# Latent attention on transposed raw x, the values' product between the first heads, and halves given back in the second mixture pair's gate

### What is the reference?

```python
hs = rms_norm_2(x, kv_in_norm);  ckv = hs @ w_dkv               # 256 + 64 columns
c_kv = rms_norm_2(ckv[..., :256], kv_norm)
k_rope = apply_rope(ckv[..., 256:], cos, sin)
k_nope, v = c_kv @ w_uk, c_kv @ w_uv                            # 8 heads of 128
cq = rms_norm_2(rms_norm_2(x, attn_norm) @ wq_down, q_norm)     # 384 columns
q = cq @ wq_up                                                  # 8 heads of 128 + 64, the 64 turned by apply_rope
p = softmax(mask((q_nope @ k_nope.T + q_rope @ k_rope.T) * ATTN_SCALE))
x = x + (p @ v) @ wo
# before and after it, a mixture of 32 experts, 2 of them for each row:
x = x + sum_over_chosen(gate * (silu(h @ w_gate[e]) * (h @ w_up[e])) @ w_down[e])
```

### What does the change do?

The normalization ahead of the latent attention is taken apart. TensorE transposes x as it stands; ScalarE and VectorE multiply the transposes by the gains, and the rows' factors `rstd` are applied later: in the squares of the latent rows and where `ckv`, `kr2` and `cq` are written. The transposes of the latent rows go between the two tiles of the query product. The product with `w_uv` moves from ahead of the query products to between the scores of heads 0 and 1 and their transposes, as do its copies on VectorE. In the last turn of the head loop the product with the values comes ahead of the projection, and head 7 writes to bank 0. In the mixtures the two gate places of the second pair are loaded again by halves, the first half after chunk 3 of that gate. Counters are adjusted to these; lines that only do that are partly left out.

```diff
@@ -517,7 +517,8 @@
                     last.then_inc(E("at_s_ps"), 1)
-                if between:
+                late_between = kind == "ml" and i == 9
+                if between and not late_between:
@@ -532,13 +533,17 @@
                     n = h // per_evac
-                    if h % per_evac == 0 and n >= o_banks:
+                    if late_between:
+                        pe.wait_ge(E("at_sc"), first_head(kind) + 8)
+                    elif h % per_evac == 0 and n >= o_banks:
...
                                      stop=True).then_inc(E("at_o_ps"), 1)
+                if late_between:
+                    between(i)
@@ -1334,39 +1339,68 @@
             units.load(view(units.slot()[:, 0:2 * D], 2, D), w_uk.rearrange("(c p) n -> p c n", p=P))
-            units.load(view(units.slot()[:, 0:2 * D], 2, D), w_uv.rearrange("(c p) n -> p c n", p=P))
...
                            wq_up[0].rearrange("(c p) n -> p c n", p=P)[:, :, n * 768:(n + 1) * 768])
+            units.load(view(units.slot()[:, 0:2 * D], 2, D), w_uv.rearrange("(c p) n -> p c n", p=P))
...
                 units.load(view(units.slot(), 4, D), wo_m[0].rearrange("(c p) n -> p c n", p=P)[:, 4 * n:4 * n + 4, :])
...
+        def latent_act(act, link):
+            name, values = X_DONE[6]
+            for t, n in sorted(values, key=values.get):
+                act.wait_ge(E(name), values[t, n])
+                half = slice(n * BANK, (n + 1) * BANK)
+                link(nc.scalar.activation(hs[:, t, half], x[:, t, half], ACT.Square, accum_out=ss[:, t, n:n + 1]))
+                if n == 0:
+                    link(nc.scalar.activation(ms_part[:, t:t + 1], ss[:, t, 0:1], ACT.Copy, bias=EPS, scale=1.0 / D))
+                else:
+                    nc.scalar.activation(ms[:, t:t + 1], ss[:, t, 1:2], ACT.Identity, bias=ms_part[:, t:t + 1],
+                                         scale=1.0 / D).then_inc(E("n_ms"), 1)
+            g = G("g_attn")
+            for b in range(4):
+                act.wait_ge(E("n_xd"), D_BANKS[6] + b + 1)
+                for c in range(4):
+                    j, t = 4 * (b % 2) + c, b // 2
+                    last = nc.scalar.activation(xnT[:, j, t * P:(t + 1) * P], bank(b)[:, c * P:(c + 1) * P], ACT.Copy, scale=g[:, j:j + 1])
+                last.then_inc(E("n_xa"), 1)
+        def latent_dve(dve):
+            g = G("g_kvin")
+            for b in range(4):
+                j, t = 4 * (b % 2), b // 2
+                dve.wait_ge(E("n_tr"), 4 * 6 + b + 1)
+                nc.vector.tensor_tensor(xkvT[:, j:j + 4, t * P:(t + 1) * P], bank(b, 4, P), spread(g[:, j:j + 4], 4, P),
+                                        ALU.mult).then_inc(E("n_xd"), 1)
...
                 for c in range(DC):
-                    if t == 0 and c % 2 == 0:
-                        norm_bank(pe, 6, c // 2)
+                    if c % 4 == 0:
+                        norm_bank(pe, 6, 2 * t + c // 4)
...
             units.n += 1
-            norm_done(pe, 6)
...
             for t in range(NT):
-                last = rows_of(bank(6 + t)[:, 0:Q_RANK], tile_of(xnT, t), lambda c: w[:, c, :], DC)
-                last.then_inc(E("ml_lat_ps"), 1)
+                pe.wait_ge(E("n_xa"), A_BANKS[6] + 2 * t + 2)
+                rows_of(bank(6 + t)[:, 0:Q_RANK], tile_of(xnT, t), lambda c: w[:, c, :], DC).then_inc(E("ml_lat_ps"), 1)
+                if t == 0:
+                    pe.wait_ge(E("ml_lat"), NT)
+                    pe.wait_ge(E("ml_kr"), NT)
+                    for u in range(NT):
+                        for c in range(2):
+                            nc.tensor.transpose(bank(0)[:, c * S + u * P:c * S + (u + 1) * P], ckv[:, u, c * P:(c + 1) * P], ident)
+                        last = nc.tensor.transpose(bank(1)[:, u * P:(u + 1) * P], kr2[:, u, :], ident)
+                    last.then_inc(E("ml_t_ps"), 1)
             units.n += 1
-            pe.wait_ge(E("ml_lat"), NT)
-            pe.wait_ge(E("ml_kr"), NT)
-            for t in range(NT):
-                for c in range(2):
-                    nc.tensor.transpose(bank(0)[:, c * S + t * P:c * S + (t + 1) * P], ckv[:, t, c * P:(c + 1) * P], ident)
-                last = nc.tensor.transpose(bank(1)[:, t * P:(t + 1) * P], kr2[:, t, :], ident)
-            last.then_inc(E("ml_t_ps"), 1)
@@ -1384,14 +1418,6 @@
             last.then_inc(E("ml_t_ps"), 1)
-            units.wait()
-            w = view(units.slot()[:, 0:2 * D], 2, D)
-            for t in range(NT):
-                for n in range(2):
-                    last = rows_of(bank(4 + 2 * t + n), tile_of(ckvT, t), lambda c: w[:, c, n * BANK:(n + 1) * BANK], 2)
-                    last.then_inc(E("ml_v_ps"), 1)
-            units.n += 1
-            pe.wait_ge(E("ml_v"), 2)
@@ -1422,7 +1448,23 @@
             pe.wait_ge(E("ml_qn"), 4)
-            pe.wait_ge(E("ml_v"), 4)
+            def values(t):
+                units.wait()
+                w = view(units.slot()[:, 0:2 * D], 2, D)
+                for n in range(2):
+                    rows_of(bank(4 + 2 * t + n), tile_of(ckvT, t), lambda c: w[:, c, n * BANK:(n + 1) * BANK], 2).then_inc(E("ml_v_ps"), 1)
+                units.n += t
+            def between(i):
+                if i < NT:
+                    values(i)
+                elif i == NT:
+                    pe.wait_ge(E("ml_v"), 2 * NT)
+                else:
+                    project(i - 3)
@@ -1445,8 +1487,7 @@
                     last.then_inc(E("q_used"), 1)
...
-            heads_pe(pe, "ml", score, lambda h, t: m_v[:, t, h * M_V:(h + 1) * M_V], lambda h: bank(3)[:, 0:S], 1,
-                     lambda i: project(i - 3) if i >= 3 else None)
+            heads_pe(pe, "ml", score, lambda h, t: m_v[:, t, h * M_V:(h + 1) * M_V], lambda h: bank(O_BANK[h])[:, 0:S], 1, between)
@@ -1457,12 +1498,17 @@
             return units.slot(h // 4)[:, h % 4 * QUARTER:(h % 4 + 1) * QUARTER]
...
+        O_BANK = (3,) * (M_HEADS - 1) + (0,)
...
                 h = i - 2
+                if h == 0:
+                    act.wait_ge(E("ml_v_ps"), 4)
+                    act.sem_inc(used, 1)
@@ -1475,7 +1521,9 @@
                         act.sem_inc(used, 1)
-                    link(nc.scalar.activation(m_sq[:, 0:n], bank(first + t)[:, 0:n], ACT.Square, accum_out=hss[:, t, j:j + 1]))
+                    act.wait_ge(E("n_rstd"), NT * 6 + t + 1)
+                    link(nc.scalar.activation(m_sq[:, 0:n], bank(first + t)[:, 0:n], ACT.Square, scale=rstd[:, t:t + 1],
+                                              accum_out=hss[:, t, j:j + 1]))
@@ -1527,20 +1573,18 @@
                 dve.wait_ge(E("ml_rstd"), t + 1)
-                nc.vector.tensor_scalar(ckv[:, t, 0:KV_RANK], bank(4 + t)[:, 0:KV_RANK], hrstd[:, t, 0:1], None,
-                                        ALU.mult).then_inc(E("ml_lat"), 1)
+                dve.wait_ge(E("n_rstd"), NT * 6 + t + 1)
+                nc.vector.tensor_scalar(ckv[:, t, 0:KV_RANK], bank(4 + t)[:, 0:KV_RANK], hrstd[:, t, 0:1], rstd[:, t:t + 1],
+                                        ALU.mult, ALU.mult).then_inc(E("ml_lat"), 1)
...
                                t, 1))
-                nc.vector.tensor_copy(kr2[:, t, M_ROPE:], kr2[:, t, 0:M_ROPE]).then_inc(E("ml_kr"), 1)
+                nc.vector.tensor_scalar(kr2[:, t, M_ROPE:], kr2[:, t, 0:M_ROPE], rstd[:, t:t + 1], None, ALU.mult)
+                nc.vector.tensor_scalar(kr2[:, t, 0:M_ROPE], kr2[:, t, 0:M_ROPE], rstd[:, t:t + 1], None, ALU.mult).then_inc(E("ml_kr"), 1)
...
                 dve.wait_ge(E("ml_rstd"), NT + t + 1)
-                nc.vector.tensor_scalar(cq[:, t, :], bank(6 + t)[:, 0:Q_RANK], hrstd[:, t, 1:2], None,
-                                        ALU.mult).then_inc(E("ml_lat"), 1)
-            for t in range(NT):
-                for n in range(2):
-                    dve.wait_ge(E("ml_v_ps"), 2 * t + n + 1)
-                    nc.vector.tensor_copy(m_v[:, t, n * BANK:(n + 1) * BANK], bank(4 + 2 * t + n)).then_inc(E("ml_v"), 1)
+                nc.vector.tensor_scalar(cq[:, t, :], bank(6 + t)[:, 0:Q_RANK], hrstd[:, t, 1:2], rstd[:, t:t + 1],
+                                        ALU.mult, ALU.mult).then_inc(E("ml_lat"), 1)
@@ -1563,10 +1607,14 @@
             def output(i):
...
+                if i < NT:
+                    for n in range(2):
+                        dve.wait_ge(E("ml_v_ps"), 2 * i + n + 1)
+                        nc.vector.tensor_copy(m_v[:, i, n * BANK:(n + 1) * BANK], bank(4 + 2 * i + n)).then_inc(E("ml_v"), 1)
...
                     dve.wait_ge(E("at_o"), 4 + h + 1)
-                    nc.vector.tensor_tensor(m_aT[1][:, h % 2, :], bank(3)[:, 0:S], m_aT[0][:, h % 2, :].bitcast(F32),
+                    nc.vector.tensor_tensor(m_aT[1][:, h % 2, :], bank(O_BANK[h])[:, 0:S], m_aT[0][:, h % 2, :].bitcast(F32),
@@ -1812,7 +1860,7 @@
                 nc.tensor.matmul(bank(COMBINE[n][t]), wT[:, token], lo[:, :], start=False, stop=True).then_inc(q["c_ps"], 1)
...
```

(35 more changed lines are left out.)

### What did one profiled run look like?

How to read it: one execution, slowest core, us unless ns; L and a number is a source line. 1 busy time by engine, 2 the same in 40 slices (tenths; PEclk the granted TensorE clock), 3 DMA queues, 4 the chain that set the end, 5 groups by cost and what they waited for, 6 DMA issues and landing times.

```text
span 1818.4 us, 23425 instructions
## 1 busy us (share of the span) xinstructions
PE 1728.0 (95%) x9572; PEld 1132.9 (62%) x9572; DVE 860.0 (47%) x1508; ACT 489.2 (27%) x750; POOL 20.8 (1%) x31
## 2 busy tenths in 40 slices
PE   6988999899998999899999999998899999999997
PEld 5867999897778999754444444336674444444443
DVE  3567777674657777542332332232452332332323
ACT  4445444434345444310000000012341010010001
POOL 0100000000000000000000000000000000000000
PEclk9999999999999999999999999999899999999999
DMA  9524655665434654879999999996359999999995
GB/s 371 173 70 139 208 171 199 202 178 193 168 116 140 208 198 175 306 311 412 425 425 426 426 425 425 425 418 244 129 212 393 422 424 425 425 425 427 426 423 222
DMA packets 115993, 542.39 MB, mean 298 GB/s; under 512 B 5560, under 2 KB 51776, under 8 KB 88384
## 3 DMA queue, kind: packets, MB, share of 16 engines
q1 hardware_dynamic: 115328, 538.73, 75.2%
q10 hardware_dynamic: 576, 2.41, 0.4%
HBM read 540.07 MB, written 1.05 MB: 298 GB/s over the span
## 4 chain that ended last, share of the span: by engine, by line
PE 87%; DMA 5%; DVE 4%; ACT 2%; issue 1%; SPq 1%; POOL 0%; DVEq 0%; ACTq 0%
PE PS L1830 22%; PE PS L633 12%; PE PS L634 12%; PE PS L635 11%; PE PS L1858 11%; PE PS L1784 6%; DMA work<-w_up 4%; PE PS L497 2%; PE PS L1812 2%; PE PS L1813 1%; SPq L1942 1%; PE PS L1844 1%; DMA ring<-even_w_in 1%; DVE e_w_lo L666 1%; ACT hs L412 1%
## 5 line engine op out<-in xcount | busy, mean ns | idle before, releaser
L1830 PE MATMUL PS<-ring,work 128*64 128x512 f32 x1152 | 281.4, 596 | 2.6 <-DMA ring<-w_up 2.6
L1917 DVE SCALAR_TENSOR_TENSOR work<-PS,small,work 128x512 f32<-128x512 f32 x32 | 24.0, 751 | 405.4 <-PE PS L1830 405.4
L1830 PE MATMUL PS<-work 128*64 128x512 f32 x656 | 203.6, 592 | 0.0
L1830 PEld LDWEIGHTS PS<-ring,work 128*64 128x64 f32 x1152 | 91.9, 138 | 167.5 <-issue 167.2
L1858 PE MATMUL PS<-ring,work 128*64 128x512 f32 x576 | 160.2, 598 | 1.6 <-ACT work L1883 1.6
L1784 PEld LDWEIGHTS PS<-work,hs 128*128 128x128 f32 x1024 | 118.2, 194 | 27.5 <-issue 24.3
L1784 PE MATMUL PS<-work,hs 128*128 128x128 f32 x1024 | 124.3, 280 | 2.7 <-DVE work L1767 2.7
L1858 PE MATMUL PS<-work 128*64 128x512 f32 x368 | 124.3, 598 | 0.0
L1830 PEld LDWEIGHTS PS<-work 128*64 128x64 f32 x656 | 66.3, 137 | 92.0 <-issue 92.0
L1883 ACT ACTIVATE work<-PS 128x512 f32<-128x512 f32 x32 | 19.1, 598 | 335.6 <-PE PS L1844 335.6
L1099 DVE TENSOR_TENSOR r_w_lo<-ring,r_w_hi 128x1024 fp32r<-128x1024 f32 x64 | 78.2, 1224 | 63.3 <-ACT r_w_hi L1092 62.1
(11 more groups left out here) (325 smaller groups left out, 3409.7 us busy)
## 6 DMA issues: line engine op xcount, KB each, us to landing
ring<-w_gate SPq DMA_DIRECT2D x32, 2048.0 KB, 27.7
ring<-w_down SPq DMA_DIRECT2D x32, 2048.0 KB, 26.1
ring<-w_up SPq DMA_DIRECT2D x28, 2048.0 KB, 24.9
ring<-ffn_w_up SPq DMA_DIRECT2D x22, 2048.0 KB, 8.7
work<-w_gate SPq DMA_DIRECT2D x18, 2048.0 KB, 28.6
work<-w_down SPq DMA_DIRECT2D x16, 2048.0 KB, 18.7
work<-w_up SPq DMA_DIRECT2D x14, 2048.0 KB, 22.2
ring<-ffn_w_down SPq DMA_DIRECT2D x22, 1024.0 KB, 6.1
```

The source lines that it names most:

```text
L1830: last = nc.tensor.matmul(PS[CAP * e:CAP * (e + 1), what, :], xg[:, c, CAP * e:CAP * (e + 1)], chunk_of(w[e], c), start=(c == 0), stop=(c ...
```

### How long did it take before?

| what | value |
|---|---|
| time, median of 3 runs | 1822.56 us (1819.97 to 1823.04) |
| the profiled execution: its time, its span | 1820.24 us, 1818.4 us |
| granted TensorE clock, mean | 0.981 of full speed |
| TensorE busy with matrix products | 1728.0 us, 95% |
| VectorE busy | 860.0 us, 47% |
| ScalarE busy | 489.2 us, 27% |
| memory traffic | 542.39 MB, mean 298 GB/s |
| first mixture, latent attention, second mixture end at about | 1226, 1348, 1807 us |

### What happened to the run time?

Run time stayed within half a per cent, down by 0.24%.

The changed kernel takes 1819.29 us (median of 20 runs, 1814.08 to 1824.63), the kernel before 1823.01 us in 20 runs beside it: a ratio of 0.9976, 95% interval 0.9966 to 0.9986. That is 2.6 to 6.2 us less, where 13.7 us was forecast. The profiled execution of the changed kernel took 1822.15 us (span 1820.4 us), a longer run than the median; so stretches are compared here, not spans.

A forecast was written before the change was run, and what follows sets the result against it. TensorE was taken to set the end, from the first mixture's last sum to the second router. 6.5 - 0.6 + 1.9 - 1.0 + 3.0 + 1.4 + 2.5 = 13.7 us gained, giving 1809 us, range 1802 to 1816.

The forecast's parts named there:

- 6.5 us for transposing x as it stands: Latent attention's input, after the first mixture: transposes no longer wait for normalized x, so the latent product starts 6.5 us earlier.
- halving of the transposes' time: Sixteen transposes of x ahead of the latent product: about 0.22 us each, half speed, become full speed, about 1.8 us together.
- The values' product: Eight 128x512 products, about 3.4 us, leave the product stage: 1.9 us gained, about 1 us lost before the second head's probabilities.
- The clock: First heads of the attention: the granted clock no longer drops, 3.0 us gained.
- The last turn: Last heads: of three 0.93 us waits for m_aT_lo the last two mostly go, 1.4 us gained.
- The transposes of the latent rows: Six transposes, until now in the shadow of ScalarE's squares, lie between the query tiles: 0.6 us lost.
- The halves: Mixtures: earlier half loads close a gap of about 1.5 us in each weight stream, 2.5 us gained for both.
- A clock that stays low for more heads: Attention heads: would make the kernel slower; size not in the text given, chance of any slower result 0.03.

### Why the gain was 3.7 us and not 13.7 us

**The main cause.** The forecast took 6.5 us for transposing x as it stands in place of the normalized x, because the transposes had waited 5.6 us "for" VectorE's normalized x. That step failed. Two things ended close together in that gap: the normalized x, and TensorE's own jump over the section for further rounds behind the first mixture (entered only if an expert has more rows than fit, which never happens here). The change took the first away and the second held the transposes for the same 5.6 us. With this section left out of the changed kernel the gap was 0.53 us, the latent product started 6.4 us earlier, and the kernel took 0.9931 of the kernel before (0.9905 to 0.9957) where the changed kernel takes 0.9976. The forecast's halving of the transposes' time came true there: at a granted clock of 0.52 (1231 to 1234.5 us) the sixteen took 3.54 us in the kernel before, and at 1.00 (1227 to 1229 us) they took 2.04 us in the changed kernel without the section, against the forecast's 1.8 us. With the same section left out of the kernel before, the stretch from the last sums of the first mixture to the second router shrank by 0.8 us. The 6.5 us need both: the latent product came 10.35 us after those sums began, 8.7 us with the section alone gone, 10.2 us with raw x alone, and 3.8 us with both.

**What in the section costs it.** Waiting for the flag and loading the count ahead of the last pair of experts took 0.55 us off the gap. With flag, load and branch kept and nearly all of the jumped-over instructions left out, the gap was 0.53 us again and the ratio 0.9922 (0.9897 to 0.9948). So the long jump costs about 5 us. The traces show a fetch of instructions in that time: in all six kernels with the long jump a packet of 16 KB in the instruction queue moved in the gap, and TensorE's transposes started 1.47 to 1.49 us after it had landed (1.74 us in the one execution with a gap of 7.2 us, which had two such packets); in the three kernels with the section left out or cut short none landed in the gap. In the changed kernel the 5.6 us are 3.1 us until the packet starts, 1.0 us in which it moves and 1.5 us until the transposes start. So in the kernel before, too, the jump ended last: the first tile of the normalized x was ready at 1229.24 us, and the transposes started at 1231.06 us, 1.47 us after the packet. The short jump showed no packet in the gap and an idle time of 0.53 us, which the wait for x ended; the long one showed a packet and an idle time of 5.05 to 7.2 us.

**The time ahead of the fetch.** The DMA engines were full with weights at that time: 412 GB/s and a busy share of 1.02 from 1226 to 1236 us in the changed kernel, 409 GB/s and 1.04 from 1224 to 1234 us in the kernel before. TensorE's jump over the same section behind the second mixture, where no weights moved, left it idle for 3.2 us only in the changed kernel: there the packet started 0.3 us after the last product's end (1807.83 to 1808.09 us), moved for 1.4 us, and the next product came 1.5 us after it. So what differs is the time ahead of the packet, 3.1 us against 0.3. That the weights cause the difference is the author's estimate from these two places and was not shown: no run took the weights away, and the packet itself moved in 1.0 us beside them and in 1.4 us without them.

**The values' product.** The forecast gave 1.9 us for taking the product with `w_uv` out of the product stage, less 1 us in the heads. Its size was wrong: a float32 product of 128x512 is two records in the trace, which start 0.43 us apart (16 records in 7.03 us from 1263.20 us on), not one, so the eight products take 6.8 us and not 3.4. Taking them out gave 5.3 us (6.8 less the wait for ScalarE's eviction of `cqT`, 1.3 us, which was foreseen as 1.5, and a small rest), and the first heads grew by 5.0 us. With the product put back the stretch from the first mixture's last sums to the second router grew by 0.6 us: the move is worth about half a microsecond.

**The clock.** The 3.0 us of the sum stand for a granted clock that no longer drops in the first heads; no run shows them. In the kernel before it was 0.50 from 1299 to 1303 us and 1.00 from 1311 to 1317 us, and there the cycle of one head took 10.5 us (1299.42 to 1309.90) and the next 5.8 us. In the changed kernel it dropped again: granted clock 0.62 from 1288 to 1291 us, during the first half of the values' product, and 0.50 from 1306 to 1309 us, in the fourth head's scores and the first projection, after an idle time ahead of the second head's transposes that had grown from 1.96 to 2.71 us. The head cycle at low clock took 9.0 us in place of 10.5 us, and the first half of the product gave those 1.5 us back (5.15 us against the second half's 3.7 us). The idle time grew because of VectorE's order: in both kernels it computes a part of the projection's weights (1.2 us) ahead of the third head's softmax; before, that part ended 0.1 us after TensorE's third scores (1297.58 against 1297.46 us), and now it ends 0.8 us after them (1301.04 against 1300.22 us).

**The last turn** of the head loop, with the last head's product with the values ahead of the projection, was forecast at 1.4 us and brought 1.9 to 2.1 us: with the old order put back the three waits of 0.93 us returned, and the changed kernel has one. It is the largest part of what the traces show of the gain.

**The transposes of the latent rows** between the two tiles of the query product cost 0.75 us, near the 0.6 us of the forecast: from the start of the product with `w_dkv` to that of the product with `w_uk` it took 21.09 us before and 21.84 us now. They gained nothing ahead either, since ScalarE evicts them only after its squares of the second query tile: the wait for that grew from 1.33 to 2.08 us.

**The halves**, the gate places of the second pair loaded again in two steps, were forecast at 2.5 us for both mixtures. The gap they close in the stream is small (DMA busy 0.95 of 1400 to 1405 us before, 1.00 after), and the late waits for weights were 5.3 us before, 5.1 us with halves and 6.1 us with the changed kernel's halves put back. The traces give about 1 us for both mixtures, inside the scatter. By the timed ratios, 0.9990 with the halves put back and 0.9976 without, they would be worth 2.6 us, but the intervals overlap (0.9978 to 1.0002 and 0.9966 to 0.9986): their worth stays open.

**The sum.** The stretch from the first mixture's last sums to the second router fell by 1.5 us: 0.1 us by raw x, 5.3 us by the values' product taken out and 1.9 us by the last turn, less 0.75 us for the latent transposes and 5.0 us in the first heads. The halves give perhaps 1 us. The timed gain is 2.6 to 6.2 us; what lies between is not explained by these traces.

A clock that stays low for more heads, which would have made the kernel slower, didn't come: after the one slow cycle the next took 5.8 us (1311.88 to 1317.72), as before, at a granted clock of 1.00 (1311 to 1317 us).

### What carries over to other kernels?

A wait that the profile puts down to one releaser may hide another that ends with it: before taking a chain away, ask when each instruction behind the gap could have started. Here the first tile of the normalized x was ready at 1229.24 us and its transposes started at 1231.06 us, 1.8 us that VectorE couldn't explain, an "issue" gap of 3.25 us stood behind the second mixture with the same section ahead of it, and a packet of the instruction queue moved in each of the two gaps. Keep a section that is rarely entered short or out of the way of the engine that bounds the kernel, as the jump over the long one cost about 5 us here, and when sizing moved products, count the records that one call makes.

### What did the runs show of the hardware?

- A conditional section of TensorE that wasn't entered left the engine idle for 5.05 to 5.6 us where it was long and weights streamed at 410 to 421 GB/s in the gap (7.2 us at 403 GB/s in one execution), for 2.4 to 3.3 us where it was long and no weights moved (behind the second mixture), and where it was short for 0.53 us, which the wait for x ended.
- Behind the long jump TensorE's next product started 1.47 to 1.49 us after a 16 KB packet of the instruction queue had landed, in five of six kernels, and 1.74 us in the sixth.
- ScalarE has such a section too and took up its next work within 1.35 us (idle time ahead of its first square in the kernel before, and that ended with the sum it waited for), so TensorE's 5.05 to 5.6 us did not show on ScalarE there.
- After a gap of 5.05 to 7.2 us sixteen transposes took 3.4 to 3.7 us, after one of 0.5 us 2.04 us. The granted clock was 0.50 from 1233 to 1235 us in the changed kernel, during its transposes, and 1.00 from 1227 to 1229 us with the section left out: with the long idle time the transposes took 1.3 us more.
